# Layer 1 takes long and short query tiles in turns, with the casts of new keys and values on ScalarE

## The edit

In layer 1 the tiles come in the order 8, 0, 9, 1, 10, 2, 11, 3 and so on to 15, 7. All tiles end at the same column of `WW` (before, the odd ones of tiles 0 to 7 ended at column 1032). The four tiles of a block of outputs are two long and two short ones. The two casts of each piece of keys and values go from GpSimd to ScalarE, right behind the copy into `stg`. Hunks that only follow from this in SyncE's waits and in names are left out.

```diff
@@ -91,7 +91,8 @@
 BK_S0, BK_AV0, BK_T0, BK_P0 = 0, 2, 5, 6
 BK_Z1, BK_AV1, BK_P1 = 0, 6, 7
 NZ, NA, LAG = 3, 4, 4
-W_TOP, W_MID = TW, 1032
+W_TOP = TW
+ORDER1 = [8 * y + 2 * b + x for b in range(4) for x in range(2) for y in (1, 0)]
 
 
 def tiles(si):
...
@@ -123,18 +124,19 @@
 def units1(si):
 
     out = []
-    for i in range(16):
+    for i in ORDER1:
         nk = i + 1
-        top = W_MID if i < 8 and i % 2 else W_TOP
         parts = [(0, nk)] if nk <= 8 else [(nk // 2, nk), (0, nk // 2)]
         for c, (k0, k1) in enumerate(parts):
             for h in range(2):
-                out.append(dict(i=i, h=h, nq=128, j0=k0 * 128, wd=(k1 - k0) * 128, cc=top - (nk - k0) * 128, first=c == 0,
-                                last=k0 == 0, own=True, diag=c == 0, mid=top == W_MID))
+                out.append(dict(i=i, h=h, nq=128, j0=k0 * 128, wd=(k1 - k0) * 128, cc=W_TOP - (nk - k0) * 128, first=c == 0,
+                                last=k0 == 0, own=True, diag=c == 0, quad=(i % 8) // 2, at=i % 2 + 2 * (i // 8),
+                                opens=i % 2 == 0 and i >= 8 and c == 0, closes=i % 2 == 1 and i < 8))
     if si:
         for j0, wd, own in ((PAST, TS, True), (1024, 1024, False), (0, 1024, False)):
             for h in range(2):
-                out.append(dict(i=16, h=h, nq=TS, j0=j0, wd=wd, cc=j0, first=own, last=j0 == 0, own=own, diag=own, mid=False))
+                out.append(dict(i=16, h=h, nq=TS, j0=j0, wd=wd, cc=j0, first=own, last=j0 == 0, own=own, diag=own, quad=4, at=0,
+                                opens=own, closes=j0 == 0))
     return out
 
 
...
@@ -150,6 +152,13 @@
                 break
         out.append(found)
     return out
+
+
+def quad1(row, q):
+
+    if q == 4:
+        return row[:, S:TW]
+    return row[:, 0:S].rearrange("p (y b x) -> p b y x", y=2, b=4)[:, q]
 
 
 def blocks(si):
...
@@ -632,12 +654,14 @@
             def scores1(ph, si, n, us):
                 g, x = n // len(us), us[n % len(us)]
                 w = ph * NG + g
-                s_, bi = w % 2, x["i"] // 4
+                s_ = w % 2
                 if n >= NZ:
                     pe.wait_ge(sem["dve_sc"], C("dve_sc", (ph, n - NZ)))
-                if x["first"] and x["h"] == 0 and x["i"] % 4 == 0:
-                    pe.wait_ge(sem["act_pq"], C("act_pq", (w, bi, 0)))
-                    pe.wait_ge(sem["d_kT%d" % (bi % 2)], C("d_kT%d" % (bi % 2), (w, bi)))
+                if x["opens"] and x["h"] == 0:
+                    top = {8: 2, 10: 2, 12: 3, 14: 3, 16: 4}[x["i"]]
+                    pe.wait_ge(sem["act_pq"], C("act_pq", (w, top, 0)))
+                    for bi in (top - 1, top):
+                        pe.wait_ge(sem["d_kT%d" % (bi % 2)], C("d_kT%d" % (bi % 2), (w, bi)))
                 if not x["own"] and x["j0"] == 1024 and x["h"] == 0:
                     pe.wait_ge(sem["d_kTc"], C("d_kTc", w))
                 keys = kT[s_] if x["own"] else kTc
...
@@ -653,11 +677,11 @@
                 g, x = n // len(us), us[n % len(us)]
                 w = ph * NG + g
                 s_, nq, kw, i = w % 2, x["nq"], min(128, x["wd"]), x["i"]
-                b = g * len(blocks(si)) + i // 4
-                if x["first"] and i % 4 == 0 and b:
+                b = g * len(blocks(si)) + x["quad"]
+                if x["opens"] and b:
                     pe.wait_ge(sem["act_oS"], C("act_oS", (ph, b - 1)))
-                if x["first"] and i % 2 == 0:
-                    pe.wait_ge(sem["pool_V"], C("pool_V", (w, i // 4, i % 4 if i < 16 else 0)))
+                if x["opens"]:
+                    pe.wait_ge(sem["act_V"], C("act_V", (w, i // 4, i % 4 if i < 16 else 0)))
                 if not x["own"] and x["j0"] == 1024:
                     pe.wait_ge(sem["d_vc"], C("d_vc", w))
                 for h in range(2):
...
@@ -668,7 +692,7 @@
                     for h in range(2):
                         r0, r1 = h * 64, (h + 1) * 64
                         V = Vb[s_][:kw, kt, r0:r1] if x["own"] else Vc[:, kt, r0:r1]
-                        ins = pe.matmul(PS[r0:r1, BK_AV1, (i % 4) * 128:(i % 4) * 128 + nq], V, aT[(n + h) % NA][:kw, k, 0:nq],
+                        ins = pe.matmul(PS[r0:r1, BK_AV1, x["at"] * 128:x["at"] * 128 + nq], V, aT[(n + h) % NA][:kw, k, 0:nq],
                                         start=x["first"] and k == 0, stop=x["last"] and k == nk - 1, skip_group_check=True)
                 ins.then_inc(sem["pe_av"], 1)
                 C.up("pe_av", (ph, n))
...
@@ -773,10 +797,26 @@
                     p_, n2 = min(nt, 128), min(2, (nt + 127) // 128)
                     k = STG[(w, bi, i2)]
                     act.wait_ge(sem["d_stg%d" % (k % NST)], C("d_stg%d" % (k % NST), ("n", k - NST)))
-                    act.wait_ge(sem["pool_V"], C("pool_V", ("n", k - NST)))
+                    act.wait_ge(*v_cast(k - NST))
                     act.activation(out=stg[k % NST][:p_, 0:n2, :], in_=PS[:p_, bank, 0:n2 * 256].rearrange("p (a b) -> p a b", b=256),
                                    func=AF.Copy).then_inc(sem["act_kv"], 1)
                     C.up("act_kv", (w, bi, i2))
+                    st, kt = stg[k % NST], bi * 4 + i2
+                    act.wait_ge(sem["act_kv"], C("act_kv", (w, bi, i2)))
+                    if i2 == 0 and (bi >= 2 or g):
+                        b_ = g * len(blocks(si)) + bi
+                        if b_ >= 2:
+                            g2, b2 = (b_ - 2) // len(blocks(si)), (b_ - 2) % len(blocks(si))
+                            act.wait_ge(sem["d_kT%d" % (b2 % 2)], C("d_kT%d" % (b2 % 2), (ph * NG + g2, b2)))
+                    if g >= 2 and bi == 0 and i2 == 0:
+                        act.wait_ge(sem["pe_av"], C("pe_av", (ph, (g - 1) * len(units1(si)) - 2)))
+                    act.activation(out=kb[:p_, bi % 2, i2:i2 + n2, :], in_=st[:p_, 0:n2, 0:128], func=AF.Copy).then_inc(sem["act_kb"], 1)
+                    C.up("act_kb", (w, bi, i2))
+                    C.at[("act_kb", (w, bi, "all"))] = C.n["act_kb"]
+                    C.at[("act_kb", ("n", k))] = C.n["act_kb"]
+                    act.activation(out=Vb[w % 2][:p_, kt:kt + n2, 0:128], in_=st[:p_, 0:n2, 128:256], func=AF.Copy).then_inc(sem["act_V"], 1)
+                    C.up("act_V", (w, bi, i2))
+                    C.at[("act_V", ("n", k))] = C.n["act_V"]
                 elif kind == "q":
                     act.activation(out=qT[s_][:, t0:t0 + nt], in_=PS[:, bank, :nt], func=AF.Copy).then_inc(sem["act_pq"], 1)
                     C.up("act_pq", (w, bi, 0))
...
@@ -874,9 +914,9 @@
                     n = i - LAG - 1
                     if 0 <= n < NR:
                         g, x = n // len(us), us[n % len(us)]
-                        if x["h"] == 0 and x["last"] and (x["i"] % 4 == 3 or x["i"] == 16):
-                            b = g * len(blocks(si)) + x["i"] // 4
-                            nt = blocks(si)[x["i"] // 4][2]
+                        if x["h"] == 0 and x["closes"]:
+                            b = g * len(blocks(si)) + x["quad"]
+                            nt = blocks(si)[x["quad"]][2]
                             act.wait_ge(sem["pe_av"], C("pe_av", (ph, n)))
                             if b >= 2:
                                 act.wait_ge(sem["pool_oT"], C("pool_oT", (ph, b - 2)))
...
@@ -1188,27 +1228,6 @@
                 pool.tensor_copy(out=qk16[:p_, p % 2, 2:2 + nt, :], in_=st[:p_, 0:nt, 0:128]).then_inc(sem["pool_kb"], 1)
                 C.up("pool_kb", (w, p))
                 C.at[("pool_kb", ("n", k))] = C.n["pool_kb"]
-
-            def casts1(ph, si, g, u):
-                kind, bi, i2 = u
-                w, nt = ph * NG + g, blocks(si)[bi][2]
-                p_, n2 = min(nt, 128), min(2, (nt + 127) // 128)
-                k = STG[(w, bi, i2)]
-                st = stg[k % NST]
-                pool.wait_ge(sem["act_kv"], C("act_kv", (w, bi, i2)))
-                if i2 == 0 and (bi >= 2 or g):
-                    b_ = g * len(blocks(si)) + bi
-                    if b_ >= 2:
-                        g2, b2 = (b_ - 2) // len(blocks(si)), (b_ - 2) % len(blocks(si))
-                        pool.wait_ge(sem["d_kT%d" % (b2 % 2)], C("d_kT%d" % (b2 % 2), (ph * NG + g2, b2)))
-                pool.tensor_copy(out=kb[:p_, bi % 2, i2:i2 + n2, :], in_=st[:p_, 0:n2, 0:128]).then_inc(sem["pool_kb"], 1)
-                C.up("pool_kb", (w, bi, i2))
-                C.at[("pool_kb", (w, bi, "all"))] = C.n["pool_kb"]
-                C.at[("pool_kb", ("n", k))] = C.n["pool_kb"]
-                kt = bi * 4 + i2
-                pool.tensor_copy(out=Vb[w % 2][:p_, kt:kt + n2, 0:128], in_=st[:p_, 0:n2, 128:256]).then_inc(sem["pool_V"], 1)
-                C.up("pool_V", (w, bi, i2))
-                C.at[("pool_V", ("n", k))] = C.n["pool_V"]
 
             def gate1(ph, si, g, bi):
                 w, t0, nt = ph * NG + g, bi * 512, blocks(si)[bi][2]
...
@@ -1245,9 +1264,7 @@
                                 casts0(ph, si, 0, p)
```

(38 more changed lines are left out.)

## The program it belongs to

```python
def stick_breaking_core(q, k, v, q_pos, k_pos):
    z = jnp.einsum('bqhd,bkhd->bhqk', q, k) * (DH_B ** -0.5)
    before = k_pos[None, :] < q_pos[:, None]
    log_beta = jax.nn.log_sigmoid(z)
    log_keep = jnp.where(before, log_beta - z, 0.0)
    log_keep_after = lax.cumsum(log_keep, axis=3, reverse=True) - log_keep
    a = jnp.where(before, jnp.exp(log_beta + log_keep_after), 0.0)
    return jnp.einsum('bhqk,bkhd->bqhd', a, v)

def stick_breaking_layer(x, norm_g, w_in, w_out, past_k=None, past_v=None):
    q, k, v, gate = jnp.split(rms_norm(x, norm_g) @ w_in, 4, axis=-1)
    ...
    y = (o.reshape(b, s, D_B) * jax.nn.silu(gate)) @ w_out
    return x + y, k, v
```

## Where the time went without the edit

| what | value |
|---|---|
| time, median of 3 | 3619.16 us (3617.8 to 3620.89) |
| time of the profiled execution | 3622.35 us |
| span of its slowest core | 3620.6 us |
| PE busy | 2724.7 us (75%) |
| DVE busy | 2303.5 us (64%) |
| ACT busy | 1914.0 us (53%) |
| POOL busy | 2218.6 us (61%) |
| scans, L1098, both groups | 1327.2 us busy |
| differences, L1307 | 1124.3 us busy |

### One profiled run, no edit

How to read it: one execution, slowest core, us unless ns; L and a number is a source line. 1 busy time by engine, 2 the same in 40 slices (tenths; PEclk the granted TensorE clock), 3 DMA queues, 4 the chain that set the end, 5 groups by cost and what they waited for, 6 DMA issues and landing times.

```text
span 3620.6 us, 85780 instructions; the slowest of 8 cores (3591.2 to 3620.6 us)
## 1 busy us (share of the span) xinstructions
PE 2724.7 (75%) x23352; PEld 1526.2 (42%) x23352; DVE 2303.5 (64%) x3911; ACT 1914.0 (53%) x4059; POOL 2218.6 (61%) x2938
## 2 busy tenths in 40 slices
PE   4888888887777777757788888886966667677757
PEld 2555555543333333323455555555533333233323
DVE  5555555444788888785555555553557787677884
ACT  4676777743445555442466666666344444444540
POOL 6555555413888888884455545552268887788881
PEclk9999999997888888858999999998978887678858
DMA  6312211146676776768522222221777677766756
GB/s 153 63 37 48 42 39 39 32 146 135 127 134 127 138 130 133 132 118 229 151 49 46 45 41 42 46 49 22 225 128 126 119 133 128 117 119 119 138 103 204
DMA packets 904362, 375.56 MB, mean 104 GB/s; under 512 B 713488, under 2 KB 877968, under 8 KB 903904
## 3 DMA queue, kind: packets, MB, share of 16 engines
q1 hardware_dynamic: 791136, 277.67, 35.6%
q0 software_dynamic: 103488, 58.72, 12.7%
q10 hardware_dynamic: 9280, 33.69, 2.4%
HBM read 171.25 MB, written 101.06 MB: 75 GB/s over the span
## 4 chain that ended last, share of the span: by engine, by line
PE 34%; DVE 14%; issue 13%; DMA 12%; POOL 11%; SPq 9%; ACT 6%; DVEq 1%; ACTq 0%; POOLq 0%
DMA sb_work<-sb_work 9%; PE ps L454 9%; DVE sb_work L1098 7%; POOL sb_work L1307 7%; SPq L1433 6%; PE ps L593 6%; PE ps L425 5%; PE ps L560 4%; DVE sb_work L1067 2%; PE ps L512 2%; PE ps L506 2%; ACT sb_work L828 2%; PE ps L671 2%; PE ps L647 2%; ACT ps L857 1%
## 5 line engine op out<-in xcount | busy, mean ns | idle before, releaser
L1307 POOL TENSOR_TENSOR sb_work<-sb_work 128x896 bf16<-128x896 f32 (+9 forms) x816 | 1124.3, 1388 | 289.7 <-DMA sb_work<-sb_work 163.6
L1098 DVE TENSOR_TENSOR_SCAN sb_work<-ps,sb_cf 128x640 f32<-128x640 f32 (+8 forms) x528 | 805.7, 1565 | 300.9 <-ACT ps L857 211.8
L857 ACT ACTIVATE ps<-ps 128x896 f32<-128x896 f32 (+9 forms) x816 | 607.1, 758 | 646.3 <-PE ps L647 643.3
L828 ACT ACTIVATE sb_work<-ps,sb_cf 128x512 bf16<-128x512 f32 (+1 forms) x1024 | 661.6, 664 | 226.1 <-PE ps L560 219.6
L454 PE MATMUL ps<-sb_wi,sb_hT 128*128 128x512 bf16 (+1 forms) x2112 | 642.8, 395 | 28.4 <-DVE sb_qk L988 24.9
L1098 DVE TENSOR_TENSOR_SCAN sb_work<-ps,sb_work,sb_cf 128x640 f32<-128x640 f32 (+5 forms) x288 | 521.5, 1852 | 87.1 <-ACT ps L857 76.2
L647 PE MATMUL ps<-sb_kT,sb_q 64*128 64x512 bf16 (+3 forms) x1392 | 385.8, 391 | 198.9 <-DVE sb_work L1098 180.3
L593 PE MATMUL ps<-sb_Vb,sb_work 128*128 128x129 bf16 x4352 | 467.8, 227 | 83.1 <-ACT sb_work L828 53.2
L593 PEld LDWEIGHTS ps<-sb_Vb,sb_work 128*128 128x128 bf16 x4352 | 327.0, 101 | 398.4 <-issue 256.8
L560 PE MATMUL ps<-sb_q,sb_kT 128*128 128x128 bf16 x4352 | 449.9, 226 | 0.0
L671 PE MATMUL ps<-sb_work,sb_Vb 128*64 128x128 bf16 x4368 | 237.0, 252 | 279.5 <-DMA sb_work<-sb_work 275.4
(11 more groups left out here) (96 smaller groups left out, 3418.0 us busy)
## 6 DMA issues: line engine op xcount, KB each, us to landing
sb_work<-xp SPq DMA_DIRECT2D x64, 512.0 KB, 5.9
sb_wi<-win POOLq DMA_DIRECT2D x32, 1024.0 KB, 10.5
k0p<-sb_stg SPq DMA_DIRECT2D x128, 128.0 KB, 1.9
v0p<-sb_stg SPq DMA_DIRECT2D x128, 128.0 KB, 2.1
x1p<-sb_work ACTq DMA_DIRECT2D x32, 512.0 KB, 3.7
k1p<-sb_stg SPq DMA_DIRECT2D x128, 128.0 KB, 2.0
v1p<-sb_stg SPq DMA_DIRECT2D x128, 128.0 KB, 2.0
sb_work<-x1p SPq DMA_DIRECT2D x32, 512.0 KB, 6.1
```

What stands on the lines that cost most here:

```text
L828: ins = act.activation(out=o_, in_=i_, func=AF.Exp, bias=cf[:, F_BT + g * 16 + x["d"]:F_BT + g * 16 + x["d"] + 1])
L857: act.activation(out=z, in_=z, func=AF.Sigmoid, scale=-0.125).then_inc(sem["act_sg"], 1)
L1098: dve.tensor_tensor_scan(out=WW[:nq, h, cc:cc + wd][:, ::-1], data0=z[:, ::-1], data1=m_, initial=1.0 if x["first"] else WW[:nq, h, cc + w ...
L1307: pool.tensor_tensor(out=a16[n % NA][:nq, 0:wd], in0=WW[:nq, h, cc + 1:cc + wd + 1], in1=WW[:nq, h, cc:cc + wd], op=ALU.subtract).then_inc ...
```

## On the chip

New time over old: 1.0177, so slower.

The changed kernel takes 3687.48 us, median of 4 runs, against 3620.02 us: the ratio is 1.0177, with a 95% interval of 1.0158 to 1.0195. It is 67 us slower, where 95 us less had been forecast. The profiled execution has a span of 3687.2 us; its span before was 3620.6 us.

The account below looks back on a forecast made before the run. VectorE and GpSimd bound the long tiles. Scans 81, delayed sigmoids 2, weight load 5 and other idle 5 give 93 us against 100 us a head pair, 112 us over 16, 95 us taken: 3524 us, range 3455 to 3600 us.

Parts of the forecast that it names:

- The step that failed most: VectorE in a layer 1 head pair: other idle falls from 8.4 to 5 us, counting long-tile scans waiting for short-tile differences.
- Casts: GpSimd in each layer 1 head pair: loses eight pairs of casts, 6.4 us, going from 84.9 to 78.5 us.
- the long part: Eight long tiles of a head pair, 67 of 100 us: bound by VectorE, busy 60.35 us, and GpSimd, 61.56 us.
- Sigmoids delayed by casts: ScalarE in a head pair: casts of about 0.37 us each delay sigmoids that VectorE waits for, counted as 2 us.
- The weight load: 1 MB load after the fourth unit: about four 640-wide units run ahead, leaving 5 of 10.4 us of waits.
- One head pair of the first phase: Layer 1 head pair of 100 us: some 7 us saved, applied to each of 16 head pairs, 112 us.
- The rival to the forecast: Tile pairs: shared range and casts before sigmoids put 1 us into each of 8, weight stall stays: 3650 us; slower 0.08.

## Afterwards

### Why the prediction was wrong

**Main cause.** The order of the tiles makes the kernel slower, not the casts. With the casts moved to ScalarE alone the ratio is 0.9984 (0.9951 to 1.0017); with the order changed alone the one run that counts took 3672.01 us beside 3615.48 us of the kernel before. VectorE, which does the same 1,330 us of scans, stands 453 us ahead of them instead of 388 us, and these 65 us are the 67 us of the result. They are lost where a long tile opens behind a short one: ahead of the first scans of tiles 9 to 15 VectorE stands 256 us, where it stood 85 us before. All other scans together won back 106 us.

**Why there.** Three stocks separate the engines: three units of scores in PSUM, four units between GpSimd and the transposes, and a range of the work tile that must be free (a unit is one head of one tile, with at most 1024 keys). The code counts all three in units, not in microseconds. Two units of a short tile hold 0.7 us (128 columns) to 4.5 us (1024 columns) of scans. Behind them comes a long unit. TensorE needs 0.7 us for its scores and, if a burst of projections stands ahead, up to 1.9 us more. Its range is freed by GpSimd, and only after the short tile's difference, ahead of which a gate product (1.27 us) and an output product (1.16 us) can stand. In the old order short units followed each other, and next to a long unit stood another long one whose scans covered such delays. That all three count in units is read from the code; how much each is worth is what the runs bound:

- What GpSimd does in between. Ahead of tile 15 VectorE waits 2.12 to 2.14 us for the difference of tile 6 in 14 of the 16 head pairs, where a gate product and an output product stand before that difference. In the last head pair of each phase there is no gate product, and the wait is 0.91 and 0.90 us.
- The loads. With the weight and cache loads in layer 1 cut to a strip, in both kernels, the gap was 51 us instead of 67 us (3554.33 against 3502.98 us). That it is smaller is not clear of noise; that most of it stays is.
- Projections. With a quarter of their matmuls as well, it was 33 us (3511.33 against 3478.73 us). TensorE's granted clock fell to 0.50 in both kernels and it stayed as busy, so this is no full test of them.
- The clock. It was lower in the changed kernel, 0.80 and 0.73 in the two phases of layer 1 against 0.82 and 0.76. In the pair with most projections left out it was 0.50 in both, and the new order was still 19.3 and 20.4 us longer in the two phases.
- The shared range. In that pair VectorE waited 201 us for GpSimd in the new order and 80 us in the old one. But given their own range in the complete kernel, tiles 0 to 3 brought nothing measurable (1.0157 against 1.0177): waits for GpSimd fell from 214 to 83 us and waits for sigmoids rose from 236 to 348 us. It is one of several limits that stand at the same place, and taking this one away uncovered the next. A kernel with all of them taken away was not tried.

**Point by point.**

- The step that failed most. All idle time of VectorE not put down to the weight load was forecast to fall from 8.4 to 5 us a head pair, with the wait of a long tile's scan for the short tile's difference counted in. The waits for GpSimd at the opening of tiles 9 to 15 alone are 181 us over 16 head pairs, 11 us each (62 us, 4 us each, before). The prediction priced that wait by scan and difference alone and left out what stands between them in GpSimd's program and the transposes that GpSimd waits for. Together the forecast had 12 us of idle time a head pair; it was 28.3 us, where it had been 24.3 us.
- Casts: that they take 6.4 us a head pair off GpSimd was about right as busy time: 36.7 and 41.9 us less in two stretches of eight head pairs, 4.6 and 5.2 us each (the pieces of the first head pair are cast ahead of the stretch). That it shortens the long part was wrong. GpSimd lost the same work with the casts moved alone, and the time stayed; with the new order its idle time before the differences rose from 289.7 to 449.3 us.
- Sigmoids delayed by casts, priced at 2 us: with the casts moved alone nothing moved, either way. They took 0.40 us each on ScalarE, not 0.37 us.
- The weight load: that 5 us would be left of 10.4 us of waits around it, as four 640-wide units can run ahead, was wrong. VectorE did run four such units ahead (2.87 and 2.97 us), but the trace has waits of 3.58, 5.78 and 2.65 us around them, 12.0 us. The starting point was wrong too: of the 10.4 us the first wait, 4.22 us, had begun before the load was issued, and behind the load stood 6.19 us before and 8.43 us after. The transposes stood for as long as before: the chain of waits has pieces of 8.88 us before and 9.53 us after, put down to them. Not counted had been the short units on both sides of these four, which cover 0.7 and 1.3 us only.
- One head pair of the first phase, 100 us with 18.8 us idle, stood for all 16. The eight of the second phase, with the sample and the cache reloads, take 113 us each, and 43.5 of the 62.8 us were lost there.
- The rival to the forecast, 1 us in each of the 8 tile pairs from the shared range and the casts with the stall of the weight load kept, was to give 3650 us. Its own terms give more: 8 us in each of 16 head pairs are 128 us, some 3750 us. Its side and the first half of its mechanism are what came, at 8% of chance: the waits at the opening of tiles 9 to 15 grew by 171 us, 1.5 us for each of these seven places.

The Trainium skill, in "Perfetto Trace Analysis", section "Optimization Strategy", says that where the most-contended engine changes between regimes, interleaving them may improve performance. By that rule this order could have gained. Here the measurement decides: interleaved, the kernel is 1.8% slower. The same section reads a gap that repeats on an engine that should be saturated as a possible lack of buffers for the next tile. The trace agrees as to the gap: VectorE's wait of 2.13 us ahead of tile 15, for a range that tile 6 still holds, comes in 14 of 16 head pairs. But more room by itself brought no time, as the own range for tiles 0 to 3 shows.

### What to carry to other kernels

Before putting short and long work in turns, write down for each ring and each shared range how many microseconds of work it holds at its thinnest place, and compare that with the longest thing the supplier does in between; here the mean over a head pair hid it. Give a wait on an in-order engine the price of all that the engine has ahead in its program, not of the one instruction waited for. Before putting a wait down to a transfer, check that it began after the transfer was issued. And when a wait is taken away and the time stays, look at which wait grew by as much before calling the first one harmless.

### What had not been expected of the hardware

- TensorE's clock falls when most projections are left out: granted 0.50 in layer 1's attention (1.2 GHz), against 0.80 and 0.73 over the two phases of the changed kernel. TensorE stays busy for 69.76 of 90.90 us of a head pair with 406 matmuls, against 72.14 of 98.97 us with 545, so leaving work out of it did not make it free.
- A 1 MB load issued by GpSimd stands in the way of the transposes issued by SyncE: behind it GpSimd waited 5.01 us for a transpose, and with the weight and cache loads of layer 1 cut the kernel before took 3.2% less (3502.98 us, 0.9678), some 7 us a head pair. The Trainium skill, in "DMA: Bandwidth & Descriptors", section "Issuing engines are not separate DMA queues", says that DMAs run on the same 16 engines and interleave whoever starts them; by that rule a load from one engine can hold up the transposes of another, and the trace agrees with 8.88 and 9.53 us put down to transposes behind it. The new order did not change the cost of the loads much: from a ratio of 1.0177 to one of 0.9827 with the same cut, 3.5%, against 3.2%.
